# Six projection groups with 512-column matmuls over both input parts, and banks emptied in halves by two engines

### What does this kernel compute?

```python
def _hybrid_mixer(h, w_in, w_gate_up, b_gate, gla_g, ret_g, w_out):
    proj = jnp.einsum('bsd,dn->bsn', h, w_in)
    gq, gk, gv, gr, glr, rq, rk, rv, rr = jnp.split(proj, splits, axis=-1)
    log_a = jax.nn.log_sigmoid((glr @ w_gate_up + b_gate).astype(jnp.float32)) / GLA_TAU
    o_gla = _gla_chunk_causal(gq..., gk..., gv..., log_a...)
...
def _peer(h, w_q, subkeys, u_tab, v_tab):
    q = (xt @ w_q).reshape(t, PEER_HEADS, 2, PEER_QDIM // 2)
    scores = jnp.einsum('thpd,hpkd->thpk', q, subkeys).astype(jnp.float32)
    vals, idx = lax.top_k(scores, PEER_TOPK)
...
    top_s, sel = lax.top_k(cand_s, PEER_TOPK)
...
        act = jax.nn.gelu(jnp.einsum('tkd,td->tk', u_tab[eb], xb).astype(jnp.float32), approximate=False)
        return jnp.einsum('tk,tkd->td', (gb * act).astype(xb.dtype), v_tab[eb])
```

### What was edited?

Groups 0, 1 and 18 to 21 run a new `steps_h`. It uses one bank for each 128 weight columns, four banks a group: the high weights times both input parts in one 512-column matmul, then the low weights times the high input part, 256 columns, added into the bank's first half. In the last step each bank is signalled when it is complete. ScalarE copies a bank's second half to SBUF (two buffers), VectorE adds it to the first half and writes the result. The next group waits for these additions bank by bank. On VectorE the additions stand, in program order, behind the cumulative gate (group 1), before the two early routing parts (groups 18 and 19), between them (group 20), and in the second expert tile (group 21); three transposes of the expert stage move into the routing.

```diff
+            def evac_halves(g):
+                for n in range(4):
+                    m = 4 * whole_banks(g) + n
+                    if n < 3:
+                        act.wait_ge(bank_mm, 3 * whole_banks(g) + n + 1)
+                    else:
+                        act.wait_ge(step_free, used(g))
+                    if m >= 2:
+                        act.wait_ge(bank_sb, m - 1)
+                    act.activation(half_w[:, n % 2, :], bank(n)[:, T:2 * T], ACT.Copy).then_inc(cross_w, 1)
...
-            hi_steps(2, range(4))
-            evac_n(1, proj_n, 4)
-            hi_steps(2, (4, 5))
+            hi_steps(2, range(3))
+            evac_halves(1)
+            hi_steps(2, (3, 4, 5))
...
+            def add_halves(g, dst, tile):
+                for n in range(4):
+                    dve.wait_ge(cross_w, 4 * whole_banks(g) + n + 1)
+                    dve.tensor_tensor(dst[:, tile + n, :], bank(n)[:, 0:T], half_w[:, n % 2, :], ALU.add).then_inc(bank_sb, 1)
...
             dve.tensor_tensor(chunks(lvl_q), ...).then_inc(decay_d, 1)
             gq, gk = proj_n[:, 0:4, :], proj_n[:, 4:8, :]
-            dve.wait_ge(acc_free, 2 + 2)
+            add_halves(1, proj_n, 4)
+            dve.drain()
...
+            add_halves(O_END, qT, 0)
             for m in range(2):
+                add_halves(O_END + m + 1, qT, 4 * (m + 1))
                 for stage in range(8):
                     for a in range(TT):
                         route_best(stage, 4 * a + m)
+                    if m and stage >= 5:
+                        u_quarter(0, 0, stage - 5)
...
                 for f in range(4):
-                    u_quarter(i // 6, i % 6, f)
+                    if i or f == 3:
+                        u_quarter(i // 6, i % 6, f)
+                    if i == 1 and f == 1:
+                        add_halves(Q_END - 1, qT, 4 * (Q_END - 1 - O_END))
...
             def acc_wait(g):
-                if A_END - 2 <= g < A_END + 2:
+                if g in (2, 3):
+                    pe.wait_ge(bank_sb, 4 + 2 * (g - 1))
+                elif A_END - 2 <= g < A_END + 2:
...
+            def steps_h(g, ks=range(STEPS)):
+                for k in ks:
+                    pe.wait_ge(lo_done, STEPS * g + k + 1)
+                    for n in range(4):
+                        if k == 0:
+                            if g == O_END:
+                                pe.wait_ge(acc_free, freed(O_END + 1))
+                            elif g:
+                                pe.wait_ge(bank_sb, 4 * whole_banks(g) + n - 3)
+                        for kt in (2 * k, 2 * k + 1):
+                            c = slice(kt % 2 * COL + n * P, kt % 2 * COL + (n + 1) * P)
+                            pe.matmul(bank(n), w_hi[:, k % HI_RING, c], xT[:, :, kt, :], start=kt == 0, stop=False)
+                            ins = pe.matmul(bank(n)[:, 0:T], w_lo[:, k, c], xT_hi[:, kt, :], start=False, stop=kt == KT - 1)
+                        if k == STEPS - 1 and n < 3:
+                            ins.then_inc(bank_mm, 1)
+                    ins.then_inc(step_free, 1)
...
+            pe.wait_ge(bank_sb, 4 * 5 + 1)
             u_tile(0, 0, begun=False)
```

More of the change, by code:

```diff
@@ L203, in build @@
         glrT = at("glrT", CST + 4608, [P, T])
+        half_w = at("half_w", CST + 2560, [P, 2, T])
         ps = ctx.enter_context(nc.psum_tensor("ps", [P, 8, 512], F32))
@@ L235, in build @@
         far_sb, lvl_free, o_mm, o_norm = sem("far_sb"), sem("lvl_free"), sem("o_mm"), sem("o_norm")
+        bank_mm, cross_w, bank_sb = sem("bank_mm"), sem("cross_w"), sem("bank_sb")
         rot_done, rs_mm, ra_done, ro_mm, ro_norm = (sem(n) for n in ("rot_done", "rs_mm", "ra_done", "ro_mm", "ro_norm"))
@@ L268, in used, with whole_banks @@
             return RING + STEPS * g + k + 1
+        def whole_banks(g):
+            return g if g < 2 else g - O_END + 2
         def freed(g):
@@ L387, in hi_steps @@
                     act.activation(w_hi[:, k % HI_RING, :], raw[:, k, :], ACT.Copy).then_inc(hi_done, 1)
-            def evac_n(g, dst, tile):
-                act.wait_ge(step_free, used(g))
-                act.activation(dst[:, tile:tile + 4, :], bank(2 * (g % 2), 2).rearrange("p (a b) -> p a b", a=4), ACT.Copy).then_inc(acc_free, 1)
+            def evac_halves(g):
[8 more added lines that the diff above has]
+                    act.activation(half_w[:, n % 2, :], bank(n)[:, T:2 * T], ACT.Copy).then_inc(cross_w, 1)
             def evac_t(g):
@@ L430, in _ @@
             act.activation(glr_hi[:], glr_raw[:], ACT.Copy).then_inc(glrw_hi, 1)
-            hi_steps(1, range(4))
-            evac_n(0, proj_n, 0)
-            hi_steps(1, (4,))
+            hi_steps(1, range(3))
+            evac_halves(0)
+            hi_steps(1, (3, 4))
             act.wait_ge(glr_done, 1)
@@ L498, in _ @@
                     evac_scores(g - O_END - 2)
-                hi_steps(g, (1, 2, 3))
-                evac_n(g - 1, qT, 4 * (g - 1 - O_END))
-                hi_steps(g, range(4, STEPS))
+                hi_steps(g, (1, 2))
+                evac_halves(g - 1)
+                hi_steps(g, range(3, STEPS))
             evac_scores(2)
@@ L535, in _ @@
             u_high(0, 1, (0, 1))
-            evac_n(Q_END - 1, qT, 4 * (Q_END - 1 - O_END))
+            evac_halves(Q_END - 1)
             u_high(0, 1, (2, 3))
             evac_scores(3)
+            act.wait_ge(bank_sb, 4 * 6)
             for j in range(2, 6):
@@ L642, in _ @@
             dve.tensor_tensor(glr_lo[:], glr_raw[:], glr_hi[:].bitcast(F32), ALU.subtract).then_inc(glrw_lo, 1)
+            add_halves(0, proj_n, 0)
             dve.wait_ge(logit_done, 1)
@@ L1191, in turned_group @@
                         turn(src, use, k + lead, *ready(k + lead))
-            pe.sem_inc(acc_free, 2)
+            pe.sem_inc(acc_free, 4)
             pe.wait_ge(keep_in, 16)
-            turned_group(0, steps_n, x_sb, 0, lambda c: (x_in[c // 2], 16), lead=2)
+            turned_group(0, steps_h, x_sb, 0, lambda c: (x_in[c // 2], 16), lead=2)
             pe.wait_ge(glrw_lo, 1)
@@ L1199, in _ @@
             ins.then_inc(glr_done, 1)
-            steps_n(1, range(3))
+            steps_h(1, range(3))
             pe.wait_ge(wup_in, 32)
@@ L1205, in _ @@
             ins.then_inc(logit_done, 1)
-            steps_n(1, range(3, STEPS))
+            steps_h(1, range(3, STEPS))
             steps_n(2)
@@ L1320, in _ @@
             pe.wait_ge(sk_sb, 4)
-            turned_group(O_END, steps_n, h1_perm, 2, lambda c: (h1p_done, 2 * (c // 2) + 2))
+            turned_group(O_END, steps_h, h1_perm, 2, lambda c: (h1p_done, 2 * (c // 2) + 2))
             def query_scores(n):
-                pe.wait_ge(acc_free, freed(O_END + n + 2))
+                pe.wait_ge(bank_sb, 4 * (n + 3))
                 if n >= 2:
@@ L1335, in _ @@
             for g in range(O_END + 1, Q_END):
-                steps_n(g, range(4))
+                steps_h(g, range(4))
                 if g == O_END + 1:
@@ L1339, in _ @@
                 query_scores(g - O_END - 1)
-                steps_n(g, range(4, STEPS))
+                steps_h(g, range(4, STEPS))
             def spread(q, r, first):
```

### What did one profiled run look like?

How to read it: one execution, slowest core, us unless ns; L and a number is a source line. 1 busy time by engine, 2 the same in 40 slices (tenths; PEclk the granted TensorE clock), 3 DMA queues, 4 the chain that set the end, 5 groups by cost and what they waited for, 6 DMA issues and landing times.

```text
span 2071.4 us, 34214 instructions
## 1 busy us (share of the span) xinstructions
PE 2031.9 (98%) x11230; PEld 1765.9 (85%) x11230; DVE 1231.7 (59%) x2137; ACT 968.9 (47%) x1435; POOL 1103.5 (53%) x697
## 2 busy tenths in 40 slices
PE   8999999989999999999999999999999999999997
PEld 8998888879988888888888888888888888888885
DVE  1744111123978777658999999965555555555557
ACT  4544334434445556584444444444444444444442
POOL 6877778886778899998777777710000000000000
PEclk9999999999999999999999999999999999999998
DMA  8655657576667777786666666665555555555553
GB/s 269 173 153 170 194 168 253 181 202 174 161 157 180 175 172 185 190 191 166 163 162 162 162 162 162 163 261 195 189 198 187 199 187 201 185 200 185 200 185 139
DMA packets 148994, 381.29 MB, mean 184 GB/s; under 512 B 15536, under 2 KB 17712, under 8 KB 131136
## 3 DMA queue, kind: packets, MB, share of 16 engines
q1 hardware_dynamic: 148928, 380.40, 64.0%
HBM read 376.15 MB, written 4.19 MB: 184 GB/s over the span
## 4 chain that ended last, share of the span: by engine, by line
PE 81%; POOL 6%; issue 5%; DVE 3%; DMA 3%; DVEq 1%; ACT 1%; SPq 1%; POOLq 0%; ACTq 0%
PE ps L1406 33%; PE ps L1366 15%; PE ps L1367 8%; PE ps L1144 7%; PE ps L1146 6%; PE ps L1145 6%; POOL u_lo L1117 4%; PE ps L1348 3%; POOL w_lo L1085 3%; DMA u_raw<-in_peer_u 2%; DVE u_t L831 1%; PE ps L1236 1%; DMA raw<-in_w_in 1%; SPq L335 0%; PE ps L1140 0%
## 5 line engine op out<-in xcount | busy, mean ns | idle before, releaser
L1366 PE MATMUL ps<-xT,u_hi 128*128 128x512 f32 x2048 | 726.9, 399 | 7.5 <-POOL u_lo L1117 7.1
L1117 POOL TENSOR_TENSOR u_lo<-u_t,u_hi 128x512 fp32r<-128x512 f32 x512 | 667.9, 1327 | 123.0 <-ACT u_hi L510 121.1
L1367 PE MATMUL ps<-xT,u_lo 128*128 128x256 f32 x2048 | 571.8, 279 | 0.0
L1085 POOL TENSOR_TENSOR w_lo<-raw,w_hi 128x1024 fp32r<-128x1024 f32 x176 | 430.1, 2452 | 127.8 <-ACT w_hi L387 127.5
L510 ACT ACTIVATE u_hi<-u_t 128x512 fp32r<-128x512 f32 x512 | 319.9, 632 | 370.3 <-DVE u_t L831 369.9
L1366 PEld LDWEIGHTS ps<-xT,u_hi 128*128 128x128 f32 x2048 | 384.3, 188 | 100.5 <-POOL u_lo L1117 13.2
L831 DVE STREAM_TRANSPOSE u_t<-u_raw 128x512 f32<-128x512 f32 x512 | 351.6, 699 | 106.0 <-DMA u_raw<-in_peer_u 78.8
L1367 PEld LDWEIGHTS ps<-xT,u_lo 128*128 128x128 f32 x2048 | 386.2, 189 | 0.0
L1090 POOL TENSOR_TENSOR small<-small 128x1 f32<-128x1 f32 (+1 forms) x3 | 2.2, 745 | 708.0 <-DVE small L1045 707.9
L387 ACT ACTIVATE w_hi<-raw 128x1024 fp32r<-128x1024 f32 x176 | 186.0, 1059 | 287.0 <-PE ps L1146 273.8
L1406 PE MATMUL ps<-v_hi,m_lo 128*128 128x512 f32 x1024 | 316.5, 389 | 0.0
(11 more groups left out here) (182 smaller groups left out, 2319.2 us busy)
## 6 DMA issues: line engine op xcount, KB each, us to landing
u_raw<-in_peer_u SPq DMA_DIRECT2D x512, 256.0 KB, 4.7
v_raw<-in_peer_v SPq DMA_DIRECT2D x128, 1024.0 KB, 4.8
raw<-in_w_in SPq DMA_DIRECT2D x112, 512.0 KB, 3.8
raw<-in_w_out SPq DMA_DIRECT2D x32, 512.0 KB, 3.8
raw<-in_w_peer_q SPq DMA_DIRECT2D x128, 128.0 KB, 3.8
x_sb<-in_x SPq DMA_DIRECT2D x4, 512.0 KB, 9.3
x_again<-in_x SPq DMA_DIRECT2D x1, 2048.0 KB, 8.6
h_dram<-o_sb SPq DMA_DIRECT2D x1, 2048.0 KB, 8.3
```

The costliest lines, as they stand in the source:

```text
L1085: pool.tensor_tensor(w_lo[:, k, :], raw[:, k, :], w_hi[:, k % HI_RING, :].bitcast(F32), ALU.subtract).then_inc(lo_done, 1)
L1117: pool.tensor_tensor(u_lo[:, r, :], u_t[:, r, :], u_hi[:, r, :].bitcast(F32), ALU.subtract).then_inc(ulo_done, 1)
L1366: pe.matmul(acc, u_hi[:, r, c], xT[:, :, kt, :], start=kt == 0, stop=False)
L1367: ins = pe.matmul(acc[:, 0:T], u_lo[:, r, c], xT_hi[:, kt, :], start=False, stop=kt == KT - 1)
```

### What were the times without the change?

| what | value |
|---|---|
| time of the profiled execution | 2073.22 us |
| its span | 2071.4 us |
| granted TensorE clock, mean | 0.995 |
| TensorE matmul busy | 2031.9 us (98%) |
| VectorE busy | 1231.7 us (59%) |
| GpSimd busy | 1103.5 us (53%) |
| ScalarE busy | 968.9 us (47%) |

### Faster or slower?

Change in run time: +0.69%.

The changed kernel takes 2088.12 us (median of 4 runs, 2087.66 to 2089.52) against 2074.48 us before (median of 4 runs): ratio 1.0069, 95% interval 1.0057 to 1.0081, so 13.6 us slower. The profiled execution took 2089.52 us with a span of 2087.6 us and a mean granted clock of 0.992.

The account below looks back on a forecast made before the run. TensorE, busy 98% of the span, was taken to set the time where the change acts. +9 (late group 2) + 5 (first expert tile) - 3 (other four groups) = +11 us gave 2085 us, range 2076 to 2093.

Parts of the forecast that it names:

- The first wait: Between groups 1 and 2: TensorE waits about 10 us for VectorE's additions behind the gate chain; group 2 starts some 9 us later.
- the end of the chain: VectorE's cumulative gate chain, ended at 82.27 before: starts about 1 us earlier, runs a little faster, ends near 79.5.
- strongest way to the other side: Gate chain ends by about 71 once GpSimd stalls, expert stage absorbs its late start: 4.8 us kept, 2069 us; faster 0.09.
- The second wait: First expert tile: waits about 6 us for the last query group's additions behind two routing parts; perhaps 5 us stay.
- The saving: Projection steps: a third fewer weight loads, 0.10 us a step, 4.8 us over 48; the other four groups return about 3.
- The first term: +9 us: group 2 starts some 9 us later; TensorE is full from there on, so this stays.
- The second term: +5 us: what stays of the first expert tile's wait of about 6 us for the last query group's additions.

### Why was the prediction right in sum, and where its steps missed?

The main cause of the measured 13.6 us is the order of VectorE's instructions. A PSUM bank is now free only after an addition on VectorE, and these additions stand in its program behind long work (the gate scans, the routing), or ahead of work that could run (the routing). With group 1's additions moved ahead of the scans and the query groups' additions moved into the routing (ScalarE's copies of the last group with them), with the same matmuls, copies and additions, the kernel took 2074.24 us: 13.9 us less than the change and equal to the kernel before (ratio 1.0002, 0.9993 to 1.0012).

*The first wait.* The prediction said that after group 1 TensorE would wait about 10 us for the gate chain (VectorE's scans, a scaling and a subtraction) and start group 2 some 9 us late. The wait was there, and shorter: 7.2 us. Group 2 started 5.9 us late (75.33 against 69.45), about 2.0 us more went by at half clock, and the attention behind group 3's first half came 7.0 us later than before. Moving these additions alone ahead of the scans brought the kernel from 2088.12 to 2080.62 us. The mis-sized term is the end of the chain, forecast for 79.5 and measured at 73.38 + 1.23 = 74.6: the four scans took 6.59 us instead of 11.00, and the scaling behind them 0.69 us instead of 2.67, because GpSimd ran out of work at 70.8 us, while TensorE waited. With the wait removed and GpSimd busy, the scans took 10.36 us again. The prediction also took 70.99, the start of ScalarE's eviction, for the end of group 1, whose last matmul ended at 69.6; so its forecast of 69.4 for the new end of group 1 was 1.3 us too late (68.1), which hid a part of the error. Its strongest way to the other side, that the chain speeds up once GpSimd stalls, was half true: not 71, but 74.6. The Trainium skill says in "SBUF — State Buffer", section "SBUF: two separate sides", that VectorE and GpSimd share a pair of ports as an exclusive lock, taken by some VectorE instructions, among them those with two inputs in SBUF, and that the one that comes second waits; the trace agrees as far as it goes, with the four scans, which have two such inputs, at 6.59 us where GpSimd stopped meanwhile and 11.00 us beside a busy one.

*The clock.* The prediction had no term for it. In 72 to 74 us the granted clock falls while TensorE idles, and about 21 matmuls then run at 0.213 us; it is the same at the first expert tile (about 1.7 us). With the first wait filled by 64 transposes, group 2 began at the same moment at 0.12 us a matmul, the clock stayed at 1.00, and the attention behind it came 2.1 us earlier. "TensorE: Matmul & The Clock Gate" of the Trainium skill, section "What's actually happening", says that half rate is the default and activity releases it; the trace agrees, with 0.50 after the idle stretch and 1.00 after some 4.4 us of matmuls.

*The second wait.* The prediction said that the first expert tile would wait 6 us for group 21's additions behind the routing, of which 5 stay. It waited 7.0 us, and the stretch from the query scores to `peer_v` became 9.0 us longer. Here the sum was mis-sized and the mechanism half seen: the prediction noted that each routing part now begins only behind a group's additions, and gave this no cost of its own. Moving only these additions into the second routing part gave 2.5 us (2085.62), not the 8.7 of the wait and its slow stretch: TensorE then waited for the first tiles' low parts instead. The other part is that the additions of the groups before keep the routing from starting when its scores arrive. In the kernel before, holding the routing back in this way cost 4.2 us by itself (2077.86 against 2073.65); with both waits removed but the routing still held, the kernel stayed 3.9 us slower than before (2077.40), and freeing the routing, with another place for the last group's additions, took 3.2 us off. The forecast that the expert stage takes back a part of its late start did not come true: it took 790.4 us in the changed kernel, 787.6 before.

*The saving.* The prediction took 0.10 us a step from the expert stage's pairs and had the later groups give back 3 us. In the query groups a step took 2.77 us instead of 2.88, as forecast; in group 1 it took 2.83 instead of 2.87. The step that failed is that this saving reaches the end. In the best order TensorE came to the first expert tile 3.2 us earlier than before, and the expert stage took 2.7 us more: by its sixth tile the lead was gone (601.7 against 601.8), with VectorE doing the same work at the same moments as before the change (589.95 against 589.97). VectorE has 24 additions more, 0.40 to 0.43 us each, 12 of them (about 4.9 us) while it is routing or feeding the first tiles. That these additions are what eats the saving fits the numbers; but VectorE also waits for expert rows there, no run took the additions away alone, and it stays open.

*The sum.* Forecast +9 + 5 - 3 = +11; the two profiles show +7.0 up to the gated attention's first matmuls, -0.1 from there to the first query scores and +9.0 to the first `peer_v` matmul, together +15.9 (the profiled executions lie 16.3 us apart, the medians 13.6). The first term was 2 too high. The second term and the saving, +5 - 3 = +2, came out together at +8.9, 7 too low. So 2085 lay close to 2088 in part by luck, as these errors have opposite signs.

### What carries over to other kernels?

When the release of a buffer moves to another engine, find what stands ahead of it in that engine's program at that moment, and also what it now stands ahead of: an in-order engine that waits for a late input holds back work that was ready. Put such short work where it falls due, inside the long work, and count the engine's new load where that engine sets the pace. An idle stretch of TensorE can cost more than its length, as the clock may fall meanwhile: here 2.0 us behind a wait of 7.2.

### What did the runs show that was not expected?

Two waits of the same length had different clocks behind them. With group 21's additions moved alone, 2.73 us of waiting inside the first expert tile were followed by pairs at 0.64 us, at a granted clock of 0.50; with the additions of groups 1 and 21 both moved, a wait of 2.74 us at the same place was followed by pairs at 0.35 us, at a granted clock of 1.00. A scan of 256 elements took 2.75 us beside a busy GpSimd, and the last two of the changed kernel's four took 1.17 us together after it had stopped.
